# Seven weight splits moved from VectorE to GpSimd, and a new order of VectorE's work in the mixing levels

**Profiler page.** How to read it: one execution, slowest core, us unless ns; L and a number is a source line. 1 busy time by engine, 2 the same in 40 slices (tenths; PEclk the granted TensorE clock), 3 DMA queues, 4 the chain that set the end, 5 groups by cost and what they waited for, 6 DMA issues and landing times.

```text
span 1203.0 us, 16353 instructions
## 1 busy us (share of the span) xinstructions
PE 1156.4 (96%) x7012; PEld 1023.1 (85%) x7012; DVE 864.5 (72%) x979; ACT 521.6 (43%) x463; POOL 83.5 (7%) x81
## 2 busy tenths in 40 slices
PE   6999999999899999998999999999999999999996
PEld 5997898878699998876789998779976877999985
DVE  5789989985756777575657677478956867767755
ACT  5556555633444444443444344343332434434430
POOL 1003612410000000000000000000001000000000
PEclk8999999999999999998999999999999999999998
DMA  8763473457357768631356768548763573676761
GB/s 321 264 242 117 164 249 137 144 183 278 140 178 276 282 252 309 233 132 40 138 190 243 304 256 308 220 145 307 283 214 136 198 256 140 245 294 257 293 241 35
DMA packets 38648, 259.96 MB, mean 216 GB/s; under 512 B 4144, under 2 KB 6448, under 8 KB 7856
## 3 DMA queue, kind: packets, MB, share of 16 engines
q1 hardware_dynamic: 36960, 251.84, 57.4%
q0 software_dynamic: 1616, 7.08, 1.6%
HBM read 257.86 MB, written 1.05 MB: 215 GB/s over the span
## 4 chain that ended last, share of the span: by engine, by line
PE 74%; DVE 15%; issue 5%; ACT 3%; DMA 3%; POOL 1%; SPq 0%; DVEq 0%; POOLq 0%; ACTq 0%
PE pair L466 33%; PE pair L501 21%; PE pair L440 13%; DVE w_lo L1141 5%; DMA raw<-stream 3%; DVE hb L1189 2%; PE tp L519 1%; ACT w_hi L773 1%; PE tp L584 1%; PE tp L746 1%; PE tp L698 1%; DVE raw L1150 1%; PE tp L684 1%; DVE qb L1337 1%; DVE at L1357 1%
## 5 line engine op out<-in xcount | busy, mean ns | idle before, releaser
L1141 DVE TENSOR_TENSOR w_lo<-raw,w_hi 128x2048 fp32r<-128x2048 f32 x182 | 428.2, 2360 | 105.0 <-ACT w_hi L773 104.9
L773 ACT ACTIVATE w_hi<-raw 128x2048 fp32r<-128x2048 f32 x182 | 344.5, 1910 | 207.0 <-DMA raw<-stream 127.0
L466 PE MATMUL pair<-ht_hi,w_lo 128*128 128x256 f32 x1184 | 335.9, 284 | 0.0
L466 PE MATMUL pair<-ht_lo,w_hi 128*128 128x256 f32 x1184 | 335.0, 283 | 0.0
L466 PE MATMUL pair<-ht_hi,w_hi 128*128 128x256 f32 x1184 | 335.0, 283 | 0.0
L466 PEld LDWEIGHTS pair<-ht_hi,w_hi 128*128 128x128 f32 x1184 | 227.2, 192 | 0.1
L466 PEld LDWEIGHTS pair<-ht_hi,w_lo 128*128 128x128 f32 x1184 | 227.2, 192 | 0.1
L466 PEld LDWEIGHTS pair<-ht_lo,w_hi 128*128 128x128 f32 x1184 | 227.2, 192 | 0.0
L440 PE MATMUL pair<-w_hi,ht_lo 128*128 128x512 f32 x384 | 157.1, 409 | 20.7 <-DVE w_lo L1141 12.2
L440 PE MATMUL pair<-w_hi,ht_hi 128*128 128x512 f32 x384 | 151.4, 394 | 0.0
L440 PE MATMUL pair<-w_lo,ht_hi 128*128 128x512 f32 x384 | 151.3, 394 | 0.0
(11 more groups left out here) (203 smaller groups left out, 1134.6 us busy)
## 6 DMA issues: line engine op xcount, KB each, us to landing
raw<-stream SPq DMA_DIRECT2D x238, 1024.0 KB, 5.0
xres<-x SPq DMA_DIRECT2D x2, 512.0 KB, 6.2
prow<-rows POOLq DMA_DIRECT2D x1, 1024.0 KB, 10.0
xres<-x POOLq DMA_DIRECT2D x2, 512.0 KB, 5.0
dt<-decay POOLq DMA_DIRECT2D x1, 1024.0 KB, 7.3
outT<-outb SPq DMA_DIRECT2D x4, 256.0 KB, 2.2
csr<-dft POOLq DMA_DIRECT2D x1, 768.0 KB, 4.6
crow<-rows POOLq DMA_DIRECT2D x1, 512.0 KB, 5.9
```

The costliest lines, as they stand in the source:

```text
L466: mm = pe.matmul(pair[use % 2][:, c, m * S:(m + 1) * S], a[:, k, m * P:(m + 1) * P], b[:, k, :], start=(k == 0 and n == 0), stop=(k == KT ...
L773: sc.activation(w_hi[:, w % WS, :], raw[:, n % RAW, :], ACT.Copy).then_inc(hi_done, 1)
L1141: v.tensor_tensor(w_lo[:, w % WS, :], raw[:, n % RAW, :], whi32[:, w % WS, :], ALU.subtract).then_inc(raw_done, 1)
```

**Timings so far.**

| | before |
|---|---|
| median of 3 runs | 1205.13 us (1204.62 to 1205.89) |
| profiled execution, own time | 1205.13 us |
| its span | 1203.0 us |
| PE busy | 1156.4 us (96%) |
| DVE busy | 864.5 us (72%) |
| ACT busy | 521.6 us (43%) |
| POOL busy | 83.5 us (7%) |
| chain that ended last | PE 74%, DVE 15%, issue 5%, ACT 3%, DMA 3%, POOL 1% |
| mean granted TensorE clock | 0.988 |

**Reference program.**

```python
h = rms_norm(x, norm_mix_pre); z = h @ w_in
a_out = hgrn2_mixer(zq, zf_f, zf_b, zi, zg, ...)      # gated linear recurrence, two directions
b_out = spatial_gating(zu, zv, ...)
mix = (sigmoid(ga) * (a_out @ w_a) + sigmoid(gb) * (b_out @ w_b)) @ w_out
x = x + rms_norm(mix, norm_mix_post)
x = x + rms_norm((silu(h2 @ w_gate) * (h2 @ w_up)) @ w_down, norm_ffn_post)   # h2 = rms_norm(x, ...)
x = x + (p @ w_ple) * sigmoid(x @ w_ple_gate)
for i in range(2):                                     # second block, mod = silu(c) @ w_ada[i] + b_ada[i]
    h = modulate(rmsnorm(x, norm_mix_g[i]), sh1, sc1)
    x = x + g1 * (fourier_mixer(h) if i == 0 else retention_mixer(h))
    h = modulate(rmsnorm(x, norm_ffn_g[i]), sh2, sc2)
    x = x + g2 * swiglu(h)
return modulate(rmsnorm(x, final_norm_g), shf, scf)
```

**Patch.** Seven of the 182 `w_lo` subtractions are computed by GpSimd: the first slab of the first feed-forward, and the first two slabs of the second feed-forward, of the retention values and of the third feed-forward. GpSimd runs them between the powers of the two row tiles. VectorE leaves them out, and waits on `raw_done` before it finishes a slab that follows one of GpSimd's. In the mixing levels, VectorE's order changes: the running totals are multiplied right behind the query update of the same level; in the first half, levels 2 to 6, and in the second, levels 1 to 6, the slab is split ahead of the copy of the scores; and at the other levels the split comes ahead of the query update.

```diff
+NORMED = {"norm1": W0["wout"] + 3, "norm3": W0["fo"] + 3, "norm4": W0["down1"] + GROUPS - 1, "norm5": W0["ro"] + 7}
+POOL_LO = [w + 1 + j for name, w in NORMED.items() for j in range(1 if name == "norm1" else 2)]
...
+            def split_los(w):
+                for c in [c for c in (w + 1, w + 2) if c in POOL_LO]:
+                    n = AT_RAW["w", c]
+                    pool.wait_ge(hi_done, c + 1)
+                    pool.wait_ge(raw_done, n)
+                    g.tensor_tensor(w_lo[:, c % WS, :], raw[:, n % RAW, :], w_hi[:, c % WS, :].bitcast(F32),
+                                    ALU.subtract).then_inc(raw_done, 1)
+
+            def norm_rsqrts(name):
+                rsqrt(RQ[name])
+                split_los(NORMED[name])
+                rsqrt(RQ[name] + 1)
...
-            rsqrt(RQ["mix"], 4)
+            rsqrt(RQ["mix"], 2)
+            split_los(NORMED["norm1"])
+            rsqrt(RQ["mix"] + 2, 2)
...
-            rsqrt(RQ["norm3"], 2)
+            norm_rsqrts("norm3")
...
-            rsqrt(RQ["norm4"], 2)
+            norm_rsqrts("norm4")
             rsqrt(RQ["av"], 8)
-            rsqrt(RQ["norm5"], 2)
+            norm_rsqrts("norm5")
...
+            def after_pool(n):
+                if ORDER[n - 1] in [("w", w) for w in POOL_LO]:
+                    dve.wait_ge(raw_done, n)
+
             def split_lo(w):
                 if w >= NW:
                     return
                 n = AT_RAW["w", w]
+                if w in POOL_LO:
+                    return
+                after_pool(n)
                 at_least(dve, hi_done, w + 1)
...
             def ada(a):
                 n = AT_RAW["a", a]
+                after_pool(n)
...
-            def totals(half, lv):
-                h = 1 << (lv - 1)
-                fa, fc = [...]
-                dve.wait_ge(hg_kupd, 7 * half + lv)
-                dve.wait_ge(hg_qupd, 8 * half + lv + 1)
-                v.tensor_tensor(fa[:, :, 0, 0:1], fa[:, :, 0, 0:1], fa[:, :, 1, 0:1], ALU.mult)
-                v.tensor_tensor(fc[:, :, 0, 0:1], fc[:, :, 0, 0:1], fc[:, :, 1, 0:1], ALU.mult).then_inc(hg_tot, 1)
+                if lv < 7:
+                    dve.wait_ge(hg_kupd, 7 * half + lv)
+                    dve.wait_ge(hg_qupd, 8 * half + lv + 1)
+                    v.tensor_tensor(fa[:, :, 0, 0:1], fa[:, :, 0, 0:1], fa[:, :, 1, 0:1], ALU.mult)
+                    v.tensor_tensor(fc[:, :, 0, 0:1], fc[:, :, 0, 0:1], fc[:, :, 1, 0:1], ALU.mult).then_inc(hg_tot, 1)
...
-            def levels(half, name):
-                for lv in range(8):
-                    take_scores(half, lv)
-                    if 0 < lv < 7:
-                        totals(half, lv)
-                    if lv < 7:
-                        query_updates(half, lv + 1)
-                    if half == 0 and lv == 0:
+            for lv in range(8):
+                if lv in (0, 1, 7):
+                    take_scores(0, lv)
+                    if lv == 0:
                         gate_u()
-                    tick(W0[name] + lv)
-            levels(0, "zi")
+                tick(W0["zi"] + lv)
+                if lv not in (0, 1, 7):
+                    take_scores(0, lv)
+                if lv < 7:
+                    query_updates(0, lv + 1)
...
-            levels(1, "ga")
+            for lv in range(8):
+                if lv in (0, 7):
+                    take_scores(1, lv)
+                tick(W0["ga"] + lv)
+                if lv not in (0, 7):
+                    take_scores(1, lv)
+                if lv < 7:
+                    query_updates(1, lv + 1)
```

More of the change, by code:

```diff
@@ L1338, in query_updates @@
                                 ALU.mult).then_inc(hg_qupd, 1)
-            def totals(half, lv):
-                h = 1 << (lv - 1)
-                fa, fc = [a[:].rearrange("p a (b two h) -> p (a b) two h", two=2, h=h) for a in (tf, tb)]
-                dve.wait_ge(hg_kupd, 7 * half + lv)
-                dve.wait_ge(hg_qupd, 8 * half + lv + 1)
-                v.tensor_tensor(fa[:, :, 0, 0:1], fa[:, :, 0, 0:1], fa[:, :, 1, 0:1], ALU.mult)
-                v.tensor_tensor(fc[:, :, 0, 0:1], fc[:, :, 0, 0:1], fc[:, :, 1, 0:1], ALU.mult).then_inc(hg_tot, 1)
+                if lv < 7:
[3 more added lines that the diff above has]
+                    v.tensor_tensor(fc[:, :, 0, 0:1], fc[:, :, 0, 0:1], fc[:, :, 1, 0:1], ALU.mult).then_inc(hg_tot, 1)
             def take_scores(half, lv):
```

**Forecast.** It took TensorE's wait for VectorE at four boundaries, and both engines nearly always busy in the mixing stages, as bounds. 3 x 2 - 1 + 0 gave about +5 us, nearer +3.5 if queues interleave kindly: 1208.7 us, range 1202.8 to 1214.5.

**Outcome.** Slower: a run takes 1.5% more time than it did.

The changed kernel takes 1223.18 us, median of four runs (1220.78 to 1225.64); the kernel before 1205.51 us beside it (1204.62 to 1206.31). The ratio is 1.0149, 95% interval 1.0132 to 1.0167: 17.7 us slower, about five times the 3.6 us that were forecast, and outside the range. The profiled execution took 1219.92 us, span 1217.8 us, mean granted clock 0.985 (before 1205.13, 1203.0 and 0.988).

The account below looks back on a forecast made before the run.

Parts of the forecast that it names:

- queues that interleave kindly: At the three two-slab boundaries, a kind interleaving of the engines' queues would bring the sum from about +5 to nearer +3.5 us.
- GpSimd and VectorE exclude each other: At the boundaries, such operations do not run side by side: a 2.28 us split takes 3.61 beside a GpSimd multiply.
- The price of that collision: GpSimd's second split between VectorE's two residual splits delays TensorE: +2 us for each of three boundaries, +0.5 to +4.5.
- The first boundary was to gain 1 us: At the first normalised boundary, with one slab moved, the kernel gains about 1 us.
- The new order in the mixing levels: Mixing stages: earlier splits help levels 2 to 6, first update comes later; about zero, plus or minus 2 us a stage.
- The sum: Whole kernel: 3 x 2 - 1 + 0, about +5 us, from three boundaries, the first boundary and the mixing stages.
- The strongest way to the other side: GpSimd's splits hide in VectorE's PSUM reads: three boundaries return 2.8 us each, the first 1, about 1196 us; faster 0.17.

**Why the prediction had the direction right and the size wrong.**

The forecast was 1208.7 us (1202.8 to 1214.5), slower by some 3.6 us; measured were 1223.2 us, slower by 17.7 us. Main cause: at three boundaries GpSimd's two slab splits (the moved subtractions, 128x2048) and VectorE's two small residual splits (128x512, of the activations that TensorE waits for) run one at a time, in turns, which makes TensorE wait 3.8 us and then restart at half its clock. The splits on GpSimd alone, without the new order, cost 12.4 us; with the second slab of each boundary back on VectorE nothing of it was left (1204.5 us against 1205.5 before). The steps that failed: the sum had no term for the clock behind TensorE's wait (4.9 us), it had the first boundary gain 1 us where about 1.3 us were lost, and it put the new order in the mixing levels at zero where it cost 2.7 us. The forecast was also taken below its own sum, for queues that interleave kindly; at none of the three boundaries did they.

- **GpSimd and VectorE exclude each other: right.** The prediction read this from the trace before: a 2.28 us split lasted 3.61 us beside a GpSimd multiply. It put GpSimd's split at 4.5 to 5.8 us and priced the case that the second one gets in between the two residual splits. It did, at all three boundaries: a slab took 4.7 us, and two residual splits of 0.69 us filled 7.07 us. The Trainium skill, SBUF — State Buffer, section SBUF: two separate sides, calls the port pair that GpSimd shares with VectorE "an exclusive lock, not a bandwidth split", held for a whole instruction; among the VectorE operations that take it are those with two SBUF inputs. The trace agrees. Between instructions that both engines had waiting, they took turns here: GpSimd's second split came ahead of VectorE's second.
- **The price of that collision: right, +2 us a boundary.** From VectorE's first work on the finished product of row tile 0 to TensorE's first product of tile 1, each of the three boundaries took 26.9 us before, and 31.2, 31.3 and 30.4 us in the changed kernel. Without the new order and with TensorE's gap filled by products that nobody reads, so that its clock stayed up, they took 28.8 to 28.9 us, 1.9 to 2.0 us more than before.
- **The clock: this term was missing.** The prediction priced TensorE's wait only as the delay itself. Behind the gap of 3.82 us the granted clock was 0.51 for 5.2 us, and 12 products came 0.43 us apart instead of 0.23, 2.4 us lost. Filling the gaps gave back 4.9 us without the new order (1217.8 to 1212.9), 1.4 to 1.6 us at each of the three boundaries by the profiles, and 5.1 us with it (1221.9 to 1216.8). The Trainium skill, TensorE: Matmul & The Clock Gate, section What's actually happening, says that the throttled state is the default and "activity releases the throttle"; the traces agree, since products that nobody reads were enough to keep the clock up. The kernel before had no gap at these places longer than about 1 us, and its clock there was 1.00. But its trace shows the price elsewhere: in the Fourier mixer, behind a gap of 3.40 us, the clock granted was 0.50 for 6 us (timeline, then busy time by stretch, of the kernel before):

```profile
551.06 0.80 PE L684 MATMUL tp<-cs_hi,ht_lo 128*128 128x512 f32 x1 [3.40 <-DVE ht_lo L1201]
...
551.00:557.00 6.00, 5.94 (x14) 4.70 (x15) 0.69 (x2) 1.01 (x2) 0.00 (x0) 0.50 0.01 1
```

- **The first boundary was to gain 1 us: wrong.** It lost: in its place GpSimd's split started 0.06 us ahead of the norm's multiplication by the row scale, which took 5.02 us instead of 0.76. From the end of the gate's first transposes (`tp<-idn,ga`), in the product ahead, to the start of tile 1 it took 50.93 us before; with the split on GpSimd it took 0.1 us more where the clock held, and 1.3 to 1.5 us more where it fell. The split costs more than that, as the profile before had a fall of the clock of its own here (0.66 over 5 us): in the run of the new order alone, where this boundary has the same instructions as before, it took 49.37 us. Beside that one the split cost 1.7 us with the clock up and 2.9 to 3.0 us where it fell. The prediction worked out a collision at the residual splits of the other three boundaries and none here. The fall in the kernel before (timeline, then busy time by stretch):

```profile
320.77 0.50 PE L440 MATMUL pair<-w_hi,ht_lo 128*128 128x512 f32 x1 [1.91 <-DVE w_lo L1141]
...
321.00:326.00 5.00, 5.00 (x20) 4.00 (x20) 3.10 (x3) 0.50 (x1) 0.40 (x1) 0.66 0.74 228
```

- **The new order in the mixing levels, about zero, plus or minus 2 us a stage: too kind.** Alone it cost 2.7 us (ratio 1.0027, 1.0014 to 1.0041); by the traces 2.3 us in the first half and 1.1 us in the second. The prediction saw that the first query update would come later, and set against it the earlier split of the later slabs; but behind the late update ScalarE waited 4.0 us and TensorE 1.8 us, and in the second half TensorE waited 2.1 us for VectorE to copy the masked scores. Of this 0.8 us came back on the way to level 4 in each half (7.3 us instead of 8.1). From level 4 on TensorE's own work sets the pace, 7.2 to 7.4 us a level with either order, so there was little to win back there. That the place of the first update is the whole of the first half's loss was read from the trace and not tried.
- **The sum.** The collisions, 3 x 1.95 = 5.9 us; the clock at the boundaries, 4.9; the first boundary, 1.3; the order, 2.7: 14.8 of 16.9 to 17.7 us. The forecast had 6, 0, -1 and 0, and took +3.5 of the 5. The last 2 to 3 us, which appear only with both parts together, stay open in the main; each of these medians has an interval of 1.6 to 2.1 us either way. One part of them shows: in two of the three profiles with both parts, one of them with the gaps filled, the clock also fell behind the second half's wait of 2.1 us (0.72 over 6 us), and the half took 54.6 us from its first to its last scores instead of 53.1.
- **The strongest way to the other side** was that GpSimd's splits hide beside VectorE's reads of PSUM, 2.8 us a boundary. With one slab a boundary this came in part: each of the three boundaries, with nothing between the residual splits, was 1.0 us shorter (25.9 us instead of 26.9), and the kernel 0.9 us faster (ratio 0.9988, 0.9977 to 0.9999).

**What to carry to other kernels.**

Work moved to GpSimd is not off VectorE's path when both work out of SBUF: each GpSimd split of 4.5 to 4.8 us held up the VectorE operation out of SBUF that came due in its span until it ended. Count each such GpSimd instruction as one that VectorE may have to sit out, and look at which short, critical VectorE operation falls into its span. Two long instructions in a row on GpSimd are worse than one, since they can land between two short ones. And where a change opens a gap in front of TensorE, price the restart at half clock beside the gap; here, behind gaps of 3.8 us, that was nearly as much again (4.9 us beside 5.9), and a gap of 3.40 us in the trace before showed it.

**What the runs showed that had not been expected.**

The clock does not fall behind every gap of one length: behind 3.63 us at the first boundary it held in one profile of the changed kernel (eight transposes in 1.09 us) and fell in another (1.97 us). In the kernel before it held there behind 2.79 us and fell behind 1.91 us a little later (0.66 over 5 us). Behind 3.8 us it fell at all three boundaries in both profiles of the changed kernel, but the slow stretch differed. The time of a run goes with it: of the 14 executions of the changed kernel, the six with a mean granted clock of 0.981 or less took 1224.6 to 1225.7 us, the eight with 0.982 or more 1219.9 to 1223.7.

Nor does every fall cost time. With the new order alone the clock fell to 0.72 over 6 us in the first half's levels; with the whole change it held there in two of three profiles, and the half took 56.3 us from its first to its last scores in all four, since TensorE waits for VectorE at the next level.

And a one-input operation out of SBUF was held up as fully as a two-input one: the norm's multiplication, 0.76 us alone, took 5.02 us beside a GpSimd split of 4.53 us, while at the boundary behind the second feed-forward VectorE's scaled reads of PSUM (2.64 us for eight) kept their length beside a GpSimd split.
